# Final layer's end: gated sums of four tiles on TensorE, earlier row loads, last tile in halves

### Which function is being tuned?

```python
    out = jax.ops.segment_sum(yb * buf_gate[:, None], buf_tok, num_segments=t_tok + 1)
    return out[:t_tok]
...
        x = x + g_f * y
    return rmsnorm(x, final_norm_g)
```

### What was edited?

The gated sums of tiles 3, 4, 6 and 7 are done by TensorE: VectorE writes each gate column as a diagonal matrix, once after the layer's experts, and a tile's sum is four f32 matmuls of 128x512 (two experts, two halves) into PSUM, which VectorE then adds to `x_rows` in one operation. Tiles 2 and 5 stay as they were. Each of the six late tiles has a buffer of its own in the room of the expert weights, so all six loads are issued one after another, the first in two halves. VectorE's order is interleaved otherwise. The last tile is added, squared, scaled and stored in halves, the second half by the sync engine's queue. Some load semaphores are merged.

```diff
@@ -202,6 +202,9 @@
         YB = 4
         y_in = [at(f"y_in{s}", [P, 2, D], SE + 8 * s * KB) for s in range(YB)]
         y_late = [at(f"y_late{s}", [P, 2, D], W0 + 8 * s * KB) for s in range(2)]
+        y_tail = [at(f"y_tail{s}", [P, 2, D], W0 + 8 * s * KB) for s in range(NT - EARLY[1])]
+        ON_PE = (3, 4, 6, 7)
+        gate_diag = at("gate_diagonals", [P, len(ON_PE), 2, P], T0 + 2 * KB)
         h_r = [at(f"h_rows{s}", [P, D], H0 + (24 + 4 * s) * KB) for s in range(2)]
         pool_w = at("pool_w", [P, PG, 2, PD], T0)
         pooledT = at("pooled_columns", [P, KD, P], T0 + 8 * KB)
@@ -353,6 +356,7 @@
 
         ps = ctx.enter_context(nc.psum_tensor("ps", [P, 8 * CH], F32))
         LATE_SUM = [ps[:, 4 * CH:6 * CH], ps[:, 6 * CH:8 * CH], ps[:, 0:2 * CH], ps[:, 2 * CH:4 * CH]]
+        TAIL_SUM = [LATE_SUM[2], LATE_SUM[3], LATE_SUM[0], LATE_SUM[1]]
         BANK = [ps[:, i * CH:(i + 1) * CH] for i in range(8)]
         PA = [ps[:, 0:D], ps[:, D:2 * D]]
         PT = ps[:, 4 * CH:6 * CH]
@@ -453,6 +455,8 @@
         moe_done, more_done = sem("moe_done"), sem("more_done")
 
         y_in_loaded = [sem(f"y_in_loaded{s}") for s in range(4)]
+        y_tail_loaded = [sem(f"y_tail_loaded{s}") for s in range(2)]
+        y_tail_second = sem("y_tail_second")
         late_summed, rows_cleared = sem("late_summed"), sem("rows_cleared")
         combined, c_ss = sem("combined"), sem("c_ss")
         h_ready, pool_T, pool_kept = sem("h_ready"), sem("pool_T"), sem("pool_kept")
@@ -471,6 +475,8 @@
 
             if t < 2:
                 return y_in[2 + t]
+            if l == 1 and t >= EARLY[1]:
+                return y_tail[t - EARLY[1]]
             if t < EARLY[l]:
                 return y_late[t - 2]
             return y_in[(t - EARLY[l]) % YB]
@@ -484,6 +490,10 @@
             if 2 <= t < EARLY[l]:
                 return 16 * (EARLY[l] - 2)
             return 16 * (2 * l + 1 + (0 if t < 2 else (t - EARLY[l]) // YB + (1 if (t - EARLY[l]) % YB >= 2 else 0)))
+
+        def tail_loaded(s):
+
+            return (y_in_loaded[s], 16 * (3 if s < 2 else 4)) if s < 4 else (y_tail_loaded[s - 4], 16)
 
         def side_steps(l, t):
@@ -713,8 +723,15 @@
 
             rows_stored(1)
             for t in range(EARLY[1], NT):
-                load_y(1, t)
-            sp.wait_ge(out_stored, 16 * NT)
+                s = t - EARLY[1]
+                if s:
+                    sp.dma_start(y_tail[s][:, :, :], y_rows(1, t)).then_inc(tail_loaded(s)[0], 16)
+                else:
+                    sp.dma_start(y_tail[0][:, 0, :], y_rows(1, t)[:, 0, :]).then_inc(tail_loaded(0)[0], 16)
+                    sp.dma_start(y_tail[0][:, 1, :], y_rows(1, t)[:, 1, :]).then_inc(y_tail_second, 16)
+            sp.wait_ge(out_ready, NT + 1)
+            sp.dma_start(outv[:, NT - 1, HALF:D], xr[:, NT - 1, HALF:D]).then_inc(out_stored, 16)
+            sp.wait_ge(out_stored, 16 * (NT + 1))
 
 
         @block.gpsimd
@@ -1156,14 +1173,27 @@
             moe(1)
 
             for k in range(NT + 2):
-                if k < NT:
+                if k < NT - 1:
                     act.wait_ge(combined, NT + k + 1)
                     ch.link(a.activation(y_buf(1, k)[:, 1, :], xr[:, k, :], ACT.Square,
                                          accum_out=ss[:, N_FINAL, k:k + 1]))
                     root(N_FINAL, k, k + 1).then_inc(c_ss, 1)
+                if k == NT - 1:
+                    for half in range(2):
+                        cols = slice(half * HALF, (half + 1) * HALF)
+                        act.wait_ge(combined, NT + k + 1 + half)
+                        a.activation(y_buf(1, k)[:, 1, cols], xr[:, k, cols], ACT.Square,
+                                     accum_out=ss_half[:, half:half + 1]).then_inc(half_squared, 1)
+                        act.wait_ge(half_squared, 2 * LAYERS + 1 + half)
+                        if half == 0:
+                            ch.link(a.activation(ss[:, N_FINAL, k:k + 1], ss_half[:, 0:1], ACT.Identity,
+                                                 bias=eps[:, :], scale=1.0 / D))
+                    a.activation(sd[:, N_FINAL, k:k + 1], ss_half[:, 1:2], ACT.Sqrt, bias=ss[:, N_FINAL, k:k + 1],
+                                 scale=1.0 / D).then_inc(c_ss, 1)
                 if k >= 2:
                     act.wait_ge(out_ready, k - 1)
-                    act.dma_start(outv[:, k - 2, :], xr[:, k - 2, :]).then_inc(out_stored, 16)
+                    cols = slice(0, HALF if k == NT + 1 else D)
+                    act.dma_start(outv[:, k - 2, cols], xr[:, k - 2, cols]).then_inc(out_stored, 16)
 
 
         @block.vector
@@ -1744,18 +1773,62 @@
             place_rows(1, 1)
             keep_table(1, 0)
             moe(1)
-            dve.wait_ge(final_loaded, 16)
-            for k in range(NT + 1):
-                if k < NT and k != EARLY[1]:
-                    combine(1, k)
-                if k >= 1:
-                    t = k - 1
-                    dve.wait_ge(c_ss, NT + t + 1)
-                    ch.link(v.reciprocal(rstd[:, N_FINAL, t:t + 1], sd[:, N_FINAL, t:t + 1]))
-                    v.scalar_tensor_tensor(out=xr[:, t, :], in0=xr[:, t, :], scalar=rstd[:, N_FINAL, t:t + 1],
-                                           in1=grow[0][:, :], op0=ALU.mult, op1=ALU.mult).then_inc(out_ready, 1)
-                if k == EARLY[1]:
-                    combine(1, k)
+            for i in range(0, len(ON_PE), 2):
+                t, shape = ON_PE[i], [P, 2, 2, P]
+                v.tensor_tensor(gate_diag[:, i:i + 2, :, :], bc(ident[:, :].unsqueeze(1).unsqueeze(1), shape),
+                                bc(gates[:, t:t + 2, :].unsqueeze(3), shape), ALU.mult).then_inc(side_ready, 1)
+
+            def tail_combine(t, half=None):
+
+                if t < EARLY[1]:
+                    combine(1, t)
+                elif t in ON_PE:
+                    i = ON_PE.index(t)
+                    dve.wait_ge(late_summed, sum(EARLY) + i + 1 + (half or 0))
+                    cols = slice(0, D) if half is None else slice(half * HALF, (half + 1) * HALF)
+                    v.tensor_tensor(xr[:, t, cols], xr[:, t, cols], TAIL_SUM[i][:, cols], ALU.add)\
+                     .then_inc(combined, 1)
+                else:
+                    s = t - EARLY[1]
+                    for i in range(2):
+                        if s and i == 0:
+                            dve.wait_ge(*tail_loaded(s))
+                        elif s == 0:
+                            dve.wait_ge(*((y_tail_second, 16) if i else tail_loaded(0)))
+                        last = v.scalar_tensor_tensor(out=xr[:, t, :], in0=y_tail[s][:, i, :],
+                                                      scalar=gates[:, t, i:i + 1], in1=xr[:, t, :],
+                                                      op0=ALU.mult, op1=ALU.add)
+                        if i == 0:
+                            ch.link(last)
+                    last.then_inc(combined, 1)
+
+            def final_rows(t, halves=1):
+
+                dve.wait_ge(c_ss, NT + t + 1)
+                ch.link(v.reciprocal(rstd[:, N_FINAL, t:t + 1], sd[:, N_FINAL, t:t + 1]))
+                for half in range(halves):
+                    cols = slice(half * D // halves, (half + 1) * D // halves)
+                    v.scalar_tensor_tensor(out=xr[:, t, cols], in0=xr[:, t, cols], scalar=rstd[:, N_FINAL, t:t + 1],
+                                           in1=grow[0][:, cols], op0=ALU.mult, op1=ALU.mult).then_inc(out_ready, 1)
+
+            dve.wait_ge(branch_gain_loaded, 64)
+            tail_combine(0)
+            tail_combine(1)
+            final_rows(0)
+            final_rows(1)
+            tail_combine(2)
+            final_rows(2)
+            tail_combine(3)
+            tail_combine(4)
+            final_rows(3)
+            tail_combine(5)
+            final_rows(4)
+            tail_combine(6)
+            final_rows(5)
+            tail_combine(7, 0)
+            final_rows(6)
+            tail_combine(7, 1)
+            final_rows(7, 2)
@@ -2144,6 +2217,24 @@
             part_table(1, 1)
             moe(1)
 
+            def tail_sums(i):
+
+                t, s = ON_PE[i], ON_PE[i] - EARLY[1]
+                pe.wait_ge(side_ready, side_steps(1, EARLY[1]) + i // 2 + 1)
+                if i >= 2:
+                    pe.wait_ge(combined, NT + i - 1)
+                pe.wait_ge(*tail_loaded(s))
+                for half in range(2):
+                    cols = slice(half * CH, (half + 1) * CH)
+                    for e in range(2):
+                        last = mm(TAIL_SUM[i][:, cols], gate_diag[:, i, e, :], y_tail[s][:, e, cols],
+                                  start=e == 0, stop=e == 1)
+                    if half or t == NT - 1:
+                        last.then_inc(late_summed, 1)
+
+            for i in range(len(ON_PE)):
+                tail_sums(i)
+
 
 # ---- launch: one core; inputs and outputs as the reference has them ----
```

(21 more changed lines are left out.)

### Where does the old version spend its time?

How to read it: one execution, slowest core, us unless ns; L and a number is a source line. 1 busy time by engine, 2 the same in 40 slices (tenths; PEclk the granted TensorE clock), 3 DMA queues, 4 the chain that set the end, 5 groups by cost and what they waited for, 6 DMA issues and landing times.

```text
span 1711.7 us, 20220 instructions
## 1 busy us (share of the span) xinstructions
PE 1624.6 (95%) x7870; PEld 1350.8 (79%) x7870; DVE 1522.1 (89%) x1212; ACT 1037.9 (61%) x865; POOL 440.8 (26%) x225
## 2 busy tenths in 40 slices
PE   3999999998999999999999989899999999999992
PEld 3787777887788888888888869788888888888881
DVE  5898977467899999999999988899999999999997
ACT  7521113225777777777777634587777777777762
POOL 2122222223235332222322100014523232222310
PEclk9899999998999999999999999899999999999996
DMA  9799643306999999999999875399999999999986
GB/s 353 229 351 350 238 153 114 153 37 238 408 351 384 383 385 387 387 384 379 384 391 389 324 290 224 118 341 375 386 380 390 383 387 387 379 387 388 382 314 259
DMA packets 130906, 552.89 MB, mean 323 GB/s; under 512 B 28357, under 2 KB 47329, under 8 KB 81657
## 3 DMA queue, kind: packets, MB, share of 16 engines
q1 hardware_dynamic: 97514, 503.30, 77.2%
q0 software_dynamic: 18432, 33.60, 5.2%
q10 hardware_dynamic: 14864, 14.69, 2.5%
HBM read 534.69 MB, written 50.37 MB: 342 GB/s over the span
## 4 chain that ended last, share of the span: by engine, by line
PE 89%; DVE 6%; ACT 3%; DMA 2%; issue 1%; POOL 0%; SPq 0%; DVEq 0%; ACTq 0%
PE ps L1983 13%; PE ps L1986 13%; PE ps L1990 13%; PE ps L2000 7%; PE ps L2003 7%; PE ps L2007 6%; PE ps L1825 3%; PE ps L1826 3%; PE ps L1827 3%; PE ps L1777 3%; PE ps L2033 2%; PE ps L1955 2%; PE ps L1957 1%; PE ps L2133 1%; PE ps L1956 1%; PE ps L1858 1%
## 5 line engine op out<-in xcount | busy, mean ns | idle before, releaser
L1582 DVE TENSOR_TENSOR unit_low<-unit,unit_high 128x2048 fp32r<-128x2048 f32 x384 | 856.8, 2288 | 5.1 <-ACT unit_high L1060 5.1
L1060 ACT ACTIVATE unit_high<-unit 128x2048 fp32r<-128x2048 f32 x384 | 735.5, 1915 | 60.6 <-DMA unit<-in_moe_w_up_dram 21.5
L838 POOL DMA_INDIRECT expert_rows<-y_out,assignment x64 | 224.8, 3513 | 780.4 <-DVE y_out L1611 757.3
L1983 PE MATMUL ps<-unit_high,block_columns_high 128*128 128x512 f32 x1024 | 280.6, 396 | 4.5 <-ACT block_columns_high L982 4.5
L1990 PE MATMUL ps<-unit_high,block_columns_low 128*128 128x512 f32 x1024 | 274.4, 390 | 0.7 <-DVE block_columns_low L1587 0.7
L1986 PE MATMUL ps<-unit_low,block_columns_high 128*128 128x512 f32 x1024 | 274.5, 390 | 0.1
L1986 PEld LDWEIGHTS ps<-unit_low,block_columns_high 128*128 128x128 f32 x1024 | 192.2, 188 | 41.6 <-DVE unit_low L1582 0.5
L1990 PEld LDWEIGHTS ps<-unit_high,block_columns_low 128*128 128x128 f32 x1024 | 192.1, 188 | 41.4 <-DVE block_columns_low L1587 1.2
L1983 PEld LDWEIGHTS ps<-unit_high,block_columns_high 128*128 128x128 f32 x1024 | 188.1, 189 | 40.9 <-ACT block_columns_high L982 5.4
L2000 PE MATMUL ps<-unit_high,act_columns_high 128*128 128x512 f32 x512 | 143.3, 402 | 1.8 <-ACT act_columns_high L1079 1.8
L1079 ACT ACTIVATE act_columns_high<-ps 128x512 fp32r<-128x512 f32 x64 | 38.3, 599 | 172.3 <-PE ps L2033 172.3
(11 more groups left out here) (247 smaller groups left out, 1959.9 us busy)
## 6 DMA issues: line engine op xcount, KB each, us to landing
unit<-in_moe_w_gate_dram SPq DMA_DIRECT2D x128, 1024.0 KB, 7.8
unit<-in_moe_w_up_dram SPq DMA_DIRECT2D x128, 1024.0 KB, 7.4
unit<-in_moe_w_down_dram SPq DMA_DIRECT2D x128, 1024.0 KB, 8.4
cond_w<-in_w_ada_dram SPq DMA_DIRECT2D x80, 512.0 KB, 5.9
y_in<-expert_rows SPq DMA_DIRECT2D x16, 1024.0 KB, 7.1
x_rows<-in_x_dram SPq DMA_DIRECT2D x8, 1024.0 KB, 9.8
cond_w<-in_w_ada_dram SPq DMA_DIRECT2D x8, 1024.0 KB, 11.0
in_w<-in_w_in_even_dram ACTq DMA_DIRECT2D x12, 512.0 KB, 9.5
```

Source lines behind the costliest of these rows:

```text
L838: g.indirect_dma_start(out=y_dram[l], out_offset=bass.IndirectOffsetOnAxis(ap=index, axis=0), in_=src[:, :], in_offset=None, bounds_check= ...
L1060: a.activation(high[k][:, :], raw[i % SLOTS][:, :], ACT.Copy).then_inc(unit_high, 1)
L1582: v.tensor_tensor(low[i % SLOTS][:, :], raw[i % SLOTS][:, :], high[k][:, :].bitcast(F32), ALU.subtract)\
L1983: mm(dst, xT_hi[:, q, :], high[k][:, cols], start=q == 0, stop=False)
```

### How fast was the old version?

| what | value |
| --- | --- |
| time, median of 3 runs | 1718.17 us (1717.68 to 1719.16) |
| span of the profiled execution | 1711.7 us |
| PE busy | 1624.6 us (95%) |
| DVE busy | 1522.1 us (89%) |
| ACT busy | 1037.9 us (61%) |
| granted TensorE clock, mean of the core | 0.979 |
| DVE's share of the chain that ended last | 6%; PE 89% |
| last tile's square with the read of its sum, in the chain of waits | 1.16 us; the root after it 0.30 us |
| issue to landing of the 1 MB row loads (from 1640 us on) | 4.9 to 10.1 us |
| issue to landing of a 512 KB store | 3.7 us |

### What happened to the run time?

Run time stayed within half a per cent, up by 0.2%.

The changed kernel takes 1720.2 us (median of 15 runs, 1718.24 to 1722.78) against 1717.41 us before (15 runs, 1712.15 to 1719.37): ratio 1.002, 95% interval 1.0013 to 1.0027. It is a little slower, by 2.8 us in the medians (and 3.5 us in the means, which the ratio fits).

A forecast was written before the change was run, and what follows sets the result against it. VectorE was taken to bound the end before; the last row comes 1.8 us later and the half store gives back about 0.4 us, so 1.4 us up: 1719.6 us, range 1717.2 to 1723.5.

The forecast's parts named there:

- no real change, 1.4 us up: Whole kernel: last row ready 1.8 us later, half store giving back about 0.4 us; 1719.6 us predicted.
- likeliest case: Whole kernel: time within 0.2% of before, chance 0.66.
- slower: Whole kernel: slower by over 0.2%, chance 0.28; about 1726 us if the clock stays at half through all four sums.
- VectorE's work set the end before: End of kernel before: VectorE's chain runs unbroken from 1679.89 to 1707.84 us; TensorE and its clock do not matter there.
- The sums begin at the low clock: TensorE's tail sums: granted clock 0.50 from 1684, tile 3's rows near 1685.5; 6.9 us a tile at half clock.
- When the sums are done: TensorE's first two tail sums: tile 3 summed near 1692 us and tile 4 near 1695.2 us.
- The rows of tile 3: Load for TensorE's first tail sum: lands near 1685.5 us, loads issued from 1678.38, 1 MB taking about 2.5 us.
- The full clock: TensorE during the tail sums: full clock returns about 5.4 us after it starts, as near the kernel's start.
- What follows tile 4's add: VectorE from 1695.2 us, add 4 included, to last scaling: 14.4 us remaining, last row ready near 1709.6 us.
- The half store gives back 0.4 us: Kernel's last store: storing the last tile in halves gives back about 0.4 us.
- Spent on waiting for TensorE: VectorE in the tail: some 5 us less work, the saved cycles spent waiting for TensorE's sums of tiles 3 and 4.
- 1.5 us wait for tile 2's root: VectorE early in the tail: now also waits 1.5 us for tile 2's square and root.

### Why was the prediction nearly right, and where its steps missed?

The prediction was 1719.6 us, "no real change, 1.4 us up"; measured were 1720.2 us, 2.8 us up. The range of 1717.2 to 1723.5 us holds it. The interval of the ratio (1.0013 to 1.0027) lies on both sides of the 0.2% that parted its likeliest case from slower. That the time itself came within 0.6 us is in part luck: the sum started from 1718.17 us, the median of three runs, and the 15 runs of before have their median at 1717.41.

**The main cause of the outcome.** The change takes 5.8 us of work from VectorE, which set the end, and VectorE then waits 4.9 us for TensorE's first two sums (2.70 us for tile 3, 2.21 us for tile 4). What is left of the gain, 0.7 us in one trace each, is less than the 3.1 us that the new order and the halves of the last tile cost: with all pairs put back on VectorE and the rest of the change kept, the time from tile 1's last expert add to the end (the tail) was 34.9 us, after the full change 34.2 us, before it 31.8 us. With the four sums made from rows already in SBUF, so that no sum waited for a load, the same stretch took 29.9 us: there the waits for the sums are gone and TensorE's help counts. Of the 4.3 us between 34.2 and 29.9 the low clock has 2.3 (below); the other 2 go with the arrival of the rows.

**VectorE's work set the end before: right.** Its chain ran from 1679.89 to 1707.84 us with no break of more than 0.2 us, and after the change that chain is broken by 7.6 us of waits.

**The sums begin at the low clock: right, and it decides.** TensorE ended the expert sums at 1682.1 us, its granted clock fell to 0.50 (1.2 GHz) near 1686.4 while it stood idle, and tile 3's sum began at 1688.64. With seven unread products put into the idle stretch the clock stayed at 1.00 (2.4 GHz), the first two sums took 7.10 us in place of 9.36, and the tail was 31.8 us, the length of before. The Trainium skill ("TensorE: Matmul & The Clock Gate", section "HAM oscillation — how this bites in real kernels") tells the same of products that wait for a DMA between groups: the wait lets the clock drop and the next group starts slow. The trace agrees, with 9.36 against 7.10 us.

**When the sums are done: two sizes off, which partly cancel.** The rows of tile 3 were put 5.6 us after the end of the expert sums and came after 6.4 (1688.51). By the figures given for it, two loads of 2.5 us from the first issue at 1678.38, they would land at 1683.4; the 2.1 us from there to the 1685.5 forecast were given no reason, and the trace has 7.6 us from the first issue (1680.87) to the landing. The full clock was put 5.4 us after TensorE's new start and came after about 4.6 (near 1693.2). Tile 4's sum was put 15.3 us after the expert sums and came after 15.9. This term was 0.6 us too small.

**What follows tile 4's add: right in its sum.** 14.4 us were added up (the terms as written make 14.3), and the trace has 1698.05 to 1712.48, 14.43 us.

**The half store gives back 0.4 us: wrong.** From the end of the last scaling to the end of the span it is 3.82 us after the change and 3.86 us before. The second half's 256 KB on the sync engine's queue took 3.4 us from issue to landing, the 256 KB on ScalarE's queue 3.7, and 512 KB before the change also 3.7 (median of eight stores): half the bytes do not land noticeably sooner. Issues with their size and the median us to landing, two lines of after and then one of before:

```profile
out_dram<-x_rows ACTq DMA_DIRECT2D x1, 256.0 KB, 3.7
out_dram<-x_rows SPq DMA_DIRECT2D x1, 256.0 KB, 3.4
```

```profile
out_dram<-x_rows ACTq DMA_DIRECT2D x8, 512.0 KB, 3.7
```

The Trainium skill ("DMA: Bandwidth & Descriptors", section "Issuing engines are not separate DMA queues") says that transfers from any engine's queue run on the same 16 DMA engines; the trace agrees in so far as the second queue brought 0.04 us.

**"Spent on waiting for TensorE": right, but not all.** The prediction named a 1.5 us wait for tile 2's root and held ScalarE's 1.0 us at the last half as a mere term of the sum, but it blamed TensorE alone. Both come from the changed order: the kernel without any TensorE sum also waits for these two roots (1.54 and 1.18 us), and its tail is 34.9 us. In the full change the 1.54 us lengthen nothing by themselves: the chain runs through the load of tile 3's rows and TensorE's two sums to 1698.02 us, and what VectorE does ahead of that only changes how long it waits for the sums. The halves do cost: undoing the last tile's halves alone took 1.2 us off the stretch after tile 4's add.

The forecast's 1.4 us and the tail's 2.4 us differ by two terms, 0.6 us for the sums that were done later and 0.4 us for the half store that gave nothing back. The whole time's 2.8 us is another 0.4 us, within the runs' spread of several us. The median times less the tails leave 1685.6 and 1686.1 us for the kernel before (two sets of runs) and 1686.0 to 1687.3 for the five kernels with the change: ahead of the tail the change costs little, and whether the merged load semaphores cost any of it was not tried alone.

### What carries over to other kernels?

Work moved from the engine that sets the end to an idle one pays as far as the idle engine's result is there when it is needed: look at when its inputs land and at which clock it wakes, not only at its busy time. Give it the items whose inputs come early relative to their use, or keep it working until they come (2.3 us of the tail here). And look at what stands between the halves when the last item is split: here one scaling between two half adds left ScalarE's last 1.2 us exposed; halves without it were not run.

### What was not expected of the hardware?

- In the run with the seven unread products TensorE stood idle again from 1697.7 to 1700.1 us, between the sums of tiles 4 and 6, and its granted clock stayed at 1.00, so tiles 6 and 7 were summed at full speed. Windows of that run (stretch, length, busy us of PE, PEld, DVE, ACT and POOL with instructions, granted clock, DMA share, GB/s):

```profile
1698.00:1700.00 2.00, 0.00 (x0) 0.00 (x0) 1.96 (x3) 1.03 (x2) 0.00 (x0) 1.00 1.02 416
1700.00:1702.00 2.00, 1.86 (x5) 0.93 (x6) 1.96 (x3) 0.42 (x3) 0.00 (x0) 1.00 1.02 420
```

- The same load, issued at the same place in the same order, let TensorE start 6.5 us after tile 1's add in two profiled executions and 7.7 us in a third, while the DMA engines were busy for a share of 0.8 to 1.05 in that stretch in all three. What made the third later was not found.
- GpSimd's issue of the last scatter took 1.24 to 1.25 us in the four traces in which VectorE writes the gate diagonals partly beside it, and 0.97 us in the two in which it writes none (before, and all pairs back on VectorE). The first row load was issued 1.23 to 1.25 us before tile 1's add in the four, 1.51 and 1.53 us before it in the two: With TensorE's sums their own loads thus start some 0.3 us later; that the writing of the diagonals is the reason was not tried alone.
